# Attention heads: conversions and low parts in another order on ScalarE and VectorE

## The diff under test

On ScalarE the conversion of the next head's queries (first two thirds) moves from rounds 2 and 5 to the end of round 4, the split of the weights from rounds 3 and 4 to the end of round 1, each behind the round's scaling. In the tail of a head ScalarE takes the last turned group ahead of a scaling, and the split of the output weights goes to the tail's end. On VectorE the same conversions move alike, and in rounds 3, 4 and at the keys (round 6) the low parts of the turned probabilities come ahead of the row maximum. At the first head keys and values are converted ahead of the queries, and GpSimd starts to load the queries without waiting for the last spills.

```diff
 # ScalarE
     def between(self, h, s, ahead):
-        if ahead and s in (2, 5):
-            self.queries_hi(s // 3)
-        if h == 1 and s in (3, 4):
-            self.kv_split(s - 3) if ahead else self.split()
+        if ahead and s == 4:
+            self.queries_hi(0)
+            self.queries_hi(1)
+        if h == 1 and s == 1:
+            for half in range(2):
+                self.kv_split(half) if ahead else self.split()
     def head_round(self, h, s, ahead, pair=-1):
...
         self.turned(s, False)
-        self.between(h, s, ahead)
         self.exponentials(s + 2, 3)
         if pair != -1:
             self.read_out(h, pair)
         self.turned(s, True)
         self.normalise(s + 2, 3)
+        self.between(h, s, ahead)
         self.B.step()
...
         self.turned(8, False)
-        if h == 1:
-            self.o_split()
         self.exponentials(0, 3)
+        self.turned(8, True)
         self.normalise(0, 3)
         self.B.step()
-        self.turned(8, True)
         self.exponentials(1, 3)
         self.normalise(1, 3)
         self.B.step()
+        if h == 1:
+            self.o_split()
...
     def heads(self):
-        for b in range(BANKS):
-            self.queries_hi(b)
+        for n in range(2):
+            a.wait_ge(k.q_spilled[n], 16 * (HEADS // 4))
+            a.wait_ge(k.q_spilled[2 + n], 16 * (HEADS // 2))
         self.keys_hi()
         self.values_hi(0, 6)
         self.values_hi(6, 5)
+        for b in range(BANKS):
+            self.queries_hi(b)
 # VectorE: between, o_split and heads move alike with queries_lo, and
     def head_round(self, h, s, ahead, pair=-1):
+        if s in (3, 4):
+            self.turned(s, False)
         self.maxima(s + 2, 3, 0 if pair == -1 else CTX if pair is None else 2 * P)
-        self.turned(s, False)
+        if s not in (3, 4):
+            self.turned(s, False)
         self.inverse_sum(3)
...
         self.head_round(h, 5, ahead, 1)
+        self.turned(6, False)
         self.maxima(8, 3, 0)
-        self.turned(6, False)
         self.inverse_sum(3)
         self.turned(6, True)
 # GpSimd
+        g.wait_ge(k.q_spilled[0], 16)
+        g.wait_ge(k.q_spilled[2], 16)
+        self.queries(0)
         for n in range(2):
             g.wait_ge(k.q_spilled[n], 16 * (HEADS // 4))
             g.wait_ge(k.q_spilled[2 + n], 16 * (HEADS // 2))
-        self.queries(0)
```

More of the change, by code:

```diff
@@ L2530, in between @@
     def between(self, h, s, ahead):
[L2532 to L2535, removed]
+        if ahead and s == 4:
+            self.queries_lo(0)
+            self.queries_lo(1)
+        if h == 1 and s == 1:
+            for half in range(2):
+                self.kv_split(half) if ahead else self.split()
     def head_round(self, h, s, ahead, pair=-1):
+        if s in (3, 4):
+            self.turned(s, False)
         self.maxima(s + 2, 3, 0 if pair == -1 else CTX if pair is None else 2 * P)
-        self.turned(s, False)
+        if s not in (3, 4):
+            self.turned(s, False)
         self.inverse_sum(3)
@@ L2597, in heads @@
         k, dve, J = self.k, self.eng, self.J
-        for b in range(BANKS):
-            self.queries_lo(b)
         self.keys_lo()
@@ L2602, in heads @@
         self.values_lo(6, 5)
+        for b in range(BANKS):
+            self.queries_lo(b)
         for s in range(2):
```

## What the kernel has to compute

```python
def block(args):
    qn_b, qr_b = args
    s = (jnp.einsum('bqhd,bkhd->bhqk', qn_b, k_nope)
         + jnp.einsum('bqhr,bkr->bhqk', qr_b, k_rope))
    p = jax.nn.softmax(s.astype(jnp.float32) * ATTN_SCALE, axis=-1).astype(v.dtype)
    return jnp.einsum('bhqk,bkhd->bqhd', p, v)
```

## Baseline

| | |
|---|---|
| median of three runs | 3374.39 us |
| profiled execution | 3380.61 us, span 3379.1 us |
| TensorE busy, granted clock | 3199.7 us (95%), 0.97 |
| VectorE, ScalarE busy | 1763.4 us (52%), 947.1 us (28%) |
| heads, stretch 1892 to 1957.8 us | TensorE 61.61, VectorE 42.46, ScalarE 45.62 us busy of 65.80, clock 0.98 |
| start of the heads, 1845 to 1892 us | TensorE 33.31 us busy of 47.00, clock 0.85 |
| first head: last spill of queries issued | 1857.54 us |
| first head: load of queries issued, first conversion | 1861.14, 1869.24 us |
| first head: second values product, first scores | 1875.39, 1881.69 us |

### One profiled run, no edit

How to read it: one execution, slowest core, us unless ns; L and a number is a source line. 1 busy time by engine, 2 the same in 40 slices (tenths; PEclk the granted TensorE clock), 3 DMA queues, 4 the chain that set the end, 5 groups by cost and what they waited for, 6 DMA issues and landing times.

```text
span 3379.1 us, 47629 instructions
## 1 busy us (share of the span) xinstructions
PE 3199.7 (95%) x18673; PEld 3098.3 (92%) x18673; DVE 1763.4 (52%) x3018; ACT 947.1 (28%) x1364; POOL 197.7 (6%) x233
## 2 busy tenths in 40 slices
PE   6999999997999999999899799989879999999997
PEld 4999999996999999999799788878779999999996
DVE  8765878878433333333636566665673333333333
ACT  4433111114211111111332555464641111111114
POOL 2100000003000000000211100000030000000002
PEclk8999999999999999999999899999989999999998
DMA  6444332330111111111113110101001111111111
GB/s 220 131 147 156 119 107 89 112 108 26 44 41 41 43 43 43 41 40 44 32 35 127 52 31 18 34 17 38 13 13 44 44 43 43 40 41 43 43 39 61
DMA packets 271962, 206.85 MB, mean 61 GB/s; under 512 B 15150, under 2 KB 243804, under 8 KB 271852
## 3 DMA queue, kind: packets, MB, share of 16 engines
q1 hardware_dynamic: 260908, 163.50, 15.9%
q0 software_dynamic: 10944, 41.85, 3.6%
HBM read 183.92 MB, written 21.40 MB: 61 GB/s over the span
## 4 chain that ended last, share of the span: by engine, by line
PE 80%; DVE 12%; issue 3%; ACT 3%; DMA 1%; SPq 0%; POOL 0%; DVEq 0%; ACTq 0%; POOLq 0%
PE set L575 65%; PE set L1066 4%; PE set L1054 3%; PE turned L797 2%; DVE pa L2169 2%; PE set L697 1%; PE set L631 1%; DVE tmp L1986 1%; DVE soft L2642 1%; DVE hlo L1995 1%; DVE x L1963 1%; ACT pr L1198 1%; PE set L1039 1%; DVE rstd L1972 1%; DVE pah L2110 1%
## 5 line engine op out<-in xcount | busy, mean ns | idle before, releaser
L575 PE MATMUL set<-hhi,whi 128*128 128x384 f32 x2856 | 659.3, 338 | 2.1 <-ACT tmp L1198 2.1
L575 PE MATMUL set<-hhi,wlo 128*128 128x384 f32 x2856 | 654.5, 337 | 0.0
L575 PE MATMUL set<-hlo,whi 128*128 128x384 f32 x2856 | 654.3, 337 | 0.0
L2187 DVE SCALAR_TENSOR_TENSOR x<-set,mod,x 128x128 f32<-128x128 f32 x720 | 400.0, 611 | 267.1 <-PE set L575 266.7
L575 PEld LDWEIGHTS set<-hhi,wlo 128*128 128x128 f32 x2856 | 514.7, 190 | 0.0
L575 PEld LDWEIGHTS set<-hhi,whi 128*128 128x128 f32 x2856 | 512.3, 190 | 2.4 <-ACT tmp L1198 2.4
L575 PEld LDWEIGHTS set<-hlo,whi 128*128 128x128 f32 x2856 | 514.4, 190 | 0.0
L1908 DVE TENSOR_TENSOR wlo<-wraw,whi 128x1024 fp32r<-128x1024 f32 x189 | 230.4, 1220 | 426.3 <-ACT whi L1198 424.4
L1198 ACT ACTIVATE whi<-wraw 128x1024 fp32r<-128x1024 f32 (+1 forms) x203 | 210.0, 1036 | 652.8 <-PE set L575 650.1
L575 PE MATMUL set<-ghi,whi 128*128 128x384 f32 x1296 | 294.8, 335 | 1.9 <-DVE x L2187 1.9
L575 PE MATMUL set<-glo,whi 128*128 128x384 f32 x1296 | 294.1, 334 | 0.0
(11 more groups left out here) (226 smaller groups left out, 4104.3 us busy)
## 6 DMA issues: line engine op xcount, KB each, us to landing
wraw<-in_f_w_in SPq DMA_DIRECT2D x176, 256.0 KB, 3.0
adu<-in_ada_w SPq DMA_DIRECT2D x48, 512.0 KB, 6.1
wraw<-in_f_w_out SPq DMA_DIRECT2D x88, 256.0 KB, 3.1
wraw<-in_a_w_in SPq DMA_DIRECT2D x64, 256.0 KB, 3.1
v_scratch<-vst POOLq DMA_DIRECT2D x16, 576.0 KB, 3.0
vld<-v_scratch POOLq DMA_DIRECT2D x16, 576.0 KB, 4.4
aldr<-in_ada_w SPq DMA_DIRECT2D x8, 1024.0 KB, 11.1
adv<-in_ada_w SPq DMA_DIRECT2D x16, 512.0 KB, 4.3
```

Of the source, the lines that this page charges most:

```text
L575: last = nc.tensor.matmul(ps[:, b, 0:cols], w, m[:, b * cols:(b + 1) * cols], start=(i == 0 and p == 0), stop=(i == n - 1 and p == 2))
L2187: last = v.scalar_tensor_tensor(dst, src, k.mod[:, gate + n, c:c + 1], dst, ALU.mult, ALU.add)
```

## A guess before measuring

The prediction took TensorE to set the end around the heads, standing still where VectorE hands over low parts late. Losses of 32 us less gains of 11 and 7 gave 14 us slower, 3388 us; range 3377 to 3397.

## Timing with the edit

Slower: a run takes 0.62% more time than it did.

The changed kernel takes 3395.11 us (median of four runs, 3390.98 to 3395.76) against 3375.47 us before (four runs beside it): a ratio of 1.0062, 95% interval 1.005 to 1.0074, so about 20 us slower.

What follows compares the result with a forecast made beforehand.

Steps and rivals of the forecast that it cites:

- Slower by about 14 us, 3388 us: Whole kernel: 14 us slower, at 3388 us; slower by over 0.2% was given a chance of 0.72.
- Loss in rounds 3 and 4: Rounds 3 and 4 of each head: low parts ahead of the maximum cost 4.1 us per even head, 2.6 per odd.
- The step behind it: Rounds 3 and 4: maxima an estimated 6.9 us apart instead of 4.0, the second starting about 4 us later.
- Loss at the keys: Keys of each head: low parts ahead of the maximum cost 0.6 us per head.
- Gain in the tail: Tail of each head: waits ahead of weighted products end, about 1 us per head, 1.7 where the split stood, 11 in all.
- Gain at the start: First head: the 11.4 us wait behind the queries' conversions ends, queries then gate the first scores; 7 us gained.
- The way to the other side: Heads and start: TensorE's products cover later maxima, about 33 of 42 us waits and 8 us go, 3333 us; faster 0.15.

## Looking back

### Why the prediction was right, and which terms were off

**The main cause: in rounds 3 and 4 the row maximum was put behind low parts that were not ready.** The kernel took 3395.11 us where it had taken 3375.47. Before, the maximum of the next block needed only its scores, so it ran while ScalarE scaled the block ahead. After the change it stands behind the low parts of this round, these need ScalarE's conversion, the conversion comes behind the scaling, the scaling behind the exponentials, and the exponentials behind the last maximum: one chain, 6.57 us from maximum to maximum where it was 4.02. With the maximum put back in these two rounds alone, and all else as changed, the kernel took 3355.29 us instead of 3395.11, and the heads 41.0 us less. With these two rounds alone swapped in the kernel before, it took 3407.06 us instead of 3375.37. The rival, that the conversions moved together into rounds 1 and 4 are the main cost, is ruled out by both.

**Slower by about 14 us, 3388 us: measured 3395.11, 20 us slower.** The forecast set a loss in the heads against two gains, and the traces show all of them. The losses and the gain at the start were also found by runs on their own; no run changed the tail alone.

- Loss in rounds 3 and 4, put at 4.1 us per even and 2.6 per odd head: the traces have 4.09 to 4.14 in even heads, 2.27 to 2.59 in odd ones and 3.33 in the last. The step behind it came out too: the period from maximum to maximum, put at 6.9 us, was 6.57, and the second maximum, put about 4 us later, came 4.04 us later, counted from the copy of products ahead of block 4's maximum. The odd head loses less because the weights' split left these rounds; the total, about 27 us, is what remains after the moves. The swap itself costs more, 41.0 us in the company of the moves and 31.9 without them: the moved conversions had shortened these rounds, and the swap spent that. With the maximum put back and the conversions still moved, the stretch from that copy to the one ahead of block 7's maximum took 16.23 us in an even head and 16.28 in an odd one, below the 17.31 and 18.81 before.
- Loss at the keys (round 6, where the low parts also went ahead of the maximum), put at 0.6 us in each of eight heads: 0.61 to 0.76 in seven of them, but 5.06 in the last. This term was mis-sized. The last head has no product of keys between the turns of block 6 and the weighted products, so TensorE waits openly for the small low part behind maximum and exponentials, 4.02 us where it was 1.23, and the weighted products after it ran at the lower clock, 6.2 us where it was 3.7. So about half of the 5.06 us is the wait and half the clock. The clock's half is not the swap's alone: in the kernel with the start of the first head changed alone, whose order at the keys is the old one, the same products came after a wait of 1.24 us and took 6.2 us as well. With the maximum put back at the keys alone the kernel took 3380.37 us, and the last head's stretch fell from 17.52 to 12.47 us. This is the largest part of what the sum missed.
- Gain in the tail, put at 11 us: 1.2 to 1.3 us per even head and, in the odd head that was read, 1.68, so about 10 us. Of TensorE's waits ahead of the weighted products the seven that stood in the tails are gone. The last head's tail is 1.12 us shorter too, but that is not the change's: its order there was not changed, the wait in it is 1.02 us in both, and its products ran at a granted clock of 0.58 before and 0.70 after. In the kernel before with rounds 3 and 4 alone swapped, and in the one with the start alone changed, the same tail took 11.64 and 11.65 us, as in the changed kernel.
- Gain at the start, put at 7 us: 5.5 us in the traces, and 3368.09 us against 3375.37 with this part alone. The queries' conversion now holds the first scores for 6.5 us, in place of 11.4 us of waiting for keys. The first scores do start 7.3 us sooner, but at the lower clock they take 1.85 us longer.

**The way to the other side, 3333 us, if TensorE's products cover the later maxima.** They do not: TensorE is through with a short round in some 4 us (4.12 from block 5's first scores at 2049.53 to block 6's at 2053.65), and the chain takes 6.57. The waits that were to go did partly go, but the kernel with the old order in rounds 3 and 4 reached 3355.29 us, so the waits removed, those at the start included, were worth 20 us net of the keys' loss, which stayed in that kernel. By difference the moves in the heads, without both swaps, would be worth 577.70 - (601.72 - 41.0 - 11.65) = 28.6 us; the kernel with both undone was not run, so that stays an estimate.

### What to carry to other kernels

Before work is put ahead of other work on one engine, ask which of the two has its inputs first: an operation whose inputs are ready, put behind one that waits for another engine, turns two overlapping chains into one, and the sum of the chain (here 1.29 + 1.48 + 1.33 + 1.36 us and the small steps between) against the time the busiest engine needs per round says what it costs. Do the sum for the first and last turn of a loop apart: where no product covered the wait, the same swap cost 5.06 us instead of 0.6 to 0.8, half of it by the wait and half by a lower clock behind it. And when several moves come in one change, undo them one at a time: here the net of 20 us hid losses of 41 and 12 us and, by difference, about 34 us of gains in heads and start.

### What the runs showed of the hardware that was not expected

A wait of TensorE can be paid twice. In the changed kernel, after a wait of 2.71 us in round 4 of an even head, one group of three score matmuls (512, 512 and 256 columns) starts 1.07 us behind the group before it, where the same two groups, 8 us earlier, are 0.59 us apart. TensorE's rows on either side, then its first weighted products in the last head of the changed kernel, then windows of the first stretch and of one in the last head of the kernel with rounds 3 and 4 alone swapped (columns: us, busy us by engine with counts, granted clock, DMA share, GB/s):

```profile
2054.32 0.76 PE L1054 MATMUL set<-ktl,qnh 128*128 128x512 f32 x3
2054.91 0.74 PE L1054 MATMUL set<-kth,qnl 128*128 128x512 f32 x3
...
2062.45 1.27 PE L1054 MATMUL set<-ktl,qnh 128*128 128x512 f32 x3
2063.52 1.23 PE L1054 MATMUL set<-kth,qnl 128*128 128x512 f32 x3
```

```profile
2454.82 0.55 PE L1066 MATMUL set<-pth,vh 128*128 128x256 f32 x1 [4.02 <-DVE ptl L2667]
2455.17 0.41 PE L1066 MATMUL set<-ptl,vh 128*128 128x256 f32 x1
2455.38 0.41 PE L1066 MATMUL set<-pth,vl 128*128 128x256 f32 x1
```

```profile
2060.00:2067.00 7.00, 5.35 (x21) 4.32 (x21) 4.03 (x9) 4.54 (x9) 0.00 (x0) 0.76 0.00 0
```

```profile
2456.00:2468.30 12.30, 9.64 (x49) 8.98 (x48) 4.90 (x9) 4.92 (x7) 0.00 (x0) 0.72 0.30 87
```

The granted clock over the first stretch is 0.76, a mix of the two levels 1.2 and 2.4 GHz. The Trainium skill, "TensorE: Matmul & The Clock Gate", section "Wait — 56ns, not 53.3ns?", gives columns divided by 1.2 GHz as the spacing of matmuls on the lower clock; for 1280 columns that is an estimate of 1.07 us, and the trace agrees. In this head it cost nothing that the trace shows, since the weighted products waited for VectorE anyway (1.02 us). In the last head of the changed kernel it fell on the weighted products themselves: they started 0.213 us apart for most of the way, at a granted clock of 0.54, and took 6.2 us, against 3.7 us in the even head. What decides in which heads a wait brings the lower level stays open: before the last pair's products the wait is 1.02 us before and after the change, and the granted clock over these products was 0.58 and 0.70.

It shows at the start too: out of the 6.5 us wait for the queries TensorE came at 0.53 of its full clock (1866.2 to 1870.3 us), so the first block's scores took 4.92 us from first to last, against 3.07 before. That is why, counted from the last scaling of the queries, they started 7.30 us sooner (18.50 us against 25.80), and the first maximum only 5.54 us sooner.
